# A mixture-of-experts block on one core: experts taken by rank of their class, scatter weights turned at an expert's head, expert outputs copied by two engines

## The chip, the core and the metric

The kernel runs on one core of one Trainium2 chip. TensorE does the matrix products, VectorE (DVE) and ScalarE (ACT) the work element by element, and SyncE (SP) issues the transfers that bring weights from HBM to the on-chip memory. The metric is the device time of one execution in microseconds (us), lower is better.

## The reference

The block has two layers of attention (four kinds of mixer) and a feed-forward part, for 256 tokens of width 1024, all in float32. The first layer's feed-forward part is dense. The second one's is a mixture of eight experts, and it is all that the change touches:

```python
logits = h @ w_router                       # 256 x 8
top_val, top_idx = lax.top_k(logits, 2)     # two experts for each token
gate = softmax(top_val)
for each expert e:                          # its tokens xb, on average 64 of them
    ys = (silu(xb @ w_gate[e]) * (xb @ w_up[e])) @ w_down[e]   # 1024 -> 3584 -> 1024
y[token] += gate * ys                       # each token sums its two experts
```

Each expert's three weight matrices hold 3 x 1024 x 3584 float32 values, 44.0 MB, and every expert's weights are read whole, however few tokens it has. How many tokens an expert has is known only once the kernel has computed the routing.

## The kernel before, in words

**Order of the whole.** The program runs layer 0 (attention, dense feed-forward), layer 1's attention, the routing, then the experts, then the last norm. Each engine has its own hand-written instruction stream, and they meet only at semaphores. The expert stage is a loop over `r` from 0 to 7 on TensorE, DVE and ACT; before the change, round `r` handles expert `r`.

**Classes.** An expert gets a class `n` by its token count: 1 up to 64 tokens, 2 up to 96, 3 up to 160, 4 above (`CAPS`, `UNITS`). The class decides how the tokens are cut: class 1 has one "half" unit of 64 tokens, class 2 adds a "quarter" unit of 32, class 3 has one "wide" unit of 128 and a quarter, class 4 two wide ones. All four bodies of code stand one after the other in the loop, and `class_of` loads the class into a register, by which a branch picks the body (lines 967 to 974).

**Steps.** An expert is worked in four steps (`ES`), each on a quarter of its 3584 hidden columns: the gate and up products (`hidden`, lines 826 and 830; `quarter`, line 841), SiLU on ACT (lines 1508, 1510), the product on DVE (line 1342), a transposition on TensorE (`turn_hidden`, lines 854 and 859), copied back by ACT (lines 1518, 1522), and the down product (`down`, lines 873 and 879), which adds up in four banks of the accumulation memory, 4 to 7.

**Weights.** A step's weights are 11.0 MB: four pieces of the gate matrix and four of the up matrix (896 KB, a twelfth of a step, each) and three of the down matrix. There is one buffer for a step. A piece of the next step may be loaded once the same piece of this step has been used (`room`, line 513; semaphores `g_used`, `u_used`, `d_used`). SP issues the pieces in a fixed order (lines 521 to 538), written out for all 32 steps, with the expert's number as a constant. In class 1 the gate pieces come free as the first products use them; in class 2 it is the quarter unit that frees gate and up pieces, and its down product that frees the down pieces.

**An expert's end.** Every token's gate value for this expert is spread on DVE into a matrix `selg` by slot (`scatter_weights`, line 1317). After the last step, TensorE turns it (line 954), DVE copies it to `selgT` (line 1350), ACT and DVE copy the expert's outputs out of banks 4 to 7 to `ys` (lines 1557 or 1559, 1356, 1360), and TensorE multiplies the two (`scatter`, line 962) back into banks 4 to 7. DVE adds these to the running sum `yacc` (line 1380), clears the banks (line 1324), and makes the next expert's `selg`. The next expert's tokens are copied to `xsT` (`window`, line 1312) while the last step still runs its down product. TensorE may run the next expert's gate and up products while DVE adds and clears, since they use banks 0 and 1, and waits for the clearing (`yzero_v`) only before the first down product.

Of the kernel before, what the change touches and what calls it, by code (L numbers as in the profile page):

```python
# [216 lines left out]
ADA_SPLIT = 6  # L217

# [54 lines left out]
def build(nc, x, c, w_ada, b_ada, g_mix, w_in, g_heads, w_out, g_ffn, w_ff_gate, w_ff_up, w_ff_down,  # L273
          w_router, w_exp_gate, w_exp_up, w_exp_down, g_final, ctab_in, btab_in, out):
    with ExitStack() as ctx:
# [78 lines left out]
        route = part(2 * (NE + 1)).rearrange("p (a r) -> p a r", a=2)  # L354
        wr = arena[:, ARENA - KC * NE:].rearrange("p (c e) -> p c e", c=KC)
        route_i = sb("route_i", [P, 2, NE + 1], I32)
# [12 lines left out]
        hsT = moe[:, 4 * EH:4 * EH + 2 * EW].rearrange("p (b n) -> p b n", b=2)  # L369

# [36 lines left out]
        selg_v, sgt_p, sgt_v = sem("scatter_weights"), sem("scatter_transposed"), sem("scatter_matrix")  # L407
# [57 lines left out]
        def _(sp):  # L465
# [55 lines left out]
            for J in range(NE * ES):  # L521
                e, j0 = J // ES, J % ES * EW
                for w, dst, at, full_w, used in ((w_exp_gate, eg, 0, full_g, g_used),
                                                 (w_exp_up, eu, KC * EW, full_u, u_used)):
                    for i in range(KP):
                        room(J, at + 2 * i * EW, at + 2 * (i + 1) * EW, used, KP * (J - 1) + i + 1)
                        sp.dma_start(dst[:, 2 * i:2 * i + 2, :],  # L527
                                     w[0, e, 2 * i * P:2 * (i + 1) * P, j0:j0 + EW].rearrange("(c p) n -> p c n", p=P))\
                            .then_inc(full_w[i], 16)
                for i in range(2):  # L530
# [3 lines left out]
                                 w_exp_down[0, e, r0:r0 + 3 * P, :].rearrange("(c p) n -> p c n", p=P)).then_inc(full_d[i], 16)  # L534
                room(J, TAIL - D, TAIL, d_used, 3 * J)
                for i in range(2):
                    r0 = j0 + i * EH + 3 * P
                    sp.dma_start(ed[64 * i:64 * i + 64, 6, :], w_exp_down[0, e, r0:r0 + 64, :]).then_inc(full_d[2], 16)
# [10 lines left out]
        def _(pe):  # L549
# [268 lines left out]
            def hidden(J, n, i, a, unit, c=0):  # L818
# [68 lines left out]
            def step(r, J, n):  # L887
# [3 lines left out]
                if n == 1:  # L891
                    hidden(J, n, 0, 0, A)
                    hidden(J, n, 0, 1, A)
                    turn_hidden(J, n, 0, "half", bank[3])
                    pe.wait_ge(yzero_v, r + 1)
                    down(J, n, 0, ALL, (0,))
                elif n == 2:
                    hidden(J, n, 0, 0, A)
                    hidden(J, n, 0, 1, A)
# [3 lines left out]
                    pe.wait_ge(yzero_v, r + 1)  # L903
# [6 lines left out]
                elif n == 3:  # L910
                    hidden(J, n, 0, 0, A, 0)
                    hidden(J, n, 0, 1, A, 0)
                    pe.wait_ge(esg_a, 4 * J + done(n, 0))
                    hidden(J, n, 1, 0, A, 1)
                    turn_hidden(J, n, 0, "wide", bank[3], 0)
                    hidden(J, n, 1, 1, A, 1)
# [3 lines left out]
                    pe.wait_ge(yzero_v, r + 1)  # L920
# [6 lines left out]
                else:  # L927
                    hidden(J, n, 0, 0, A, 0)
                    hidden(J, n, 0, 1, A, 0)
                    pe.wait_ge(esg_a, 4 * J + done(n, 0))  # L930
                    hidden(J, n, 1, 0, A, 1)
                    turn_hidden(J, n, 0, "wide", bank[2], 0)
                    hidden(J, n, 1, 1, A, 1)
                    pe.wait_ge(esg_a, 4 * J + done(n, 1))
                    hidden(J, n, 2, 0, B, 0)
                    turn_hidden(J, n, 1, "wide", bank[3], 1)
                    hidden(J, n, 2, 1, B, 0)
                    pe.wait_ge(esg_a, 4 * J + done(n, 2))
                    hidden(J, n, 3, 0, B, 1)
                    pe.wait_ge(et_a, 4 * J + done(n, 0))  # L940
                    turn_hidden(J, n, 2, "wide", bank[2], 0)
                    hidden(J, n, 3, 1, B, 1)
                    pe.wait_ge(yzero_v, r + 1)
# [3 lines left out]

            def scatter(r, n):

                tiles = range(2 if n > 2 else 1)  # L950
                pe.wait_ge(selg_v, r + 1)
                for q in tiles:
                    for b in range(2):
                        last = nc.tensor.transpose(bank[0][:, q * T + b * P:q * T + (b + 1) * P],
                                                   selg[:, b, q * P:(q + 1) * P], ident)
                last.then_inc(sgt_p, 1)
                pe.wait_ge(ys_v, r + 1)
                pe.wait_ge(ys_a, r + 1)
                for b in range(2):
                    for hf in range(2):  # L960
                        for q in tiles:
                            last = mm(bank[4 + 2 * b + hf][:, :], selgT[:, q, b * P:(b + 1) * P],  # L962
# [624 lines left out]
```

## Time and profile before

| | us |
|---|---|
| median of three runs (1771.41, 1781.99, 1783.42) | 1781.99 |
| the profiled execution's own time | 1774.51 |
| its span, first to last instruction | 1772.7 |
| TensorE busy in the span | 1594.6 (90%) |
| expert stage, first gate product to last down product | 749.6 to 1753.2 |

The profile is of one execution on the one core. TensorE's products take 90% of the span and the granted clock is 0.959 of full speed on average. The engines' busy shares are means over stages with different limits; in the expert stage both TensorE and the transfers are busy nearly all the time.

In the rows further down, a window gives its bounds, its length, the busy time and count of instructions of TensorE's products (PE), its weight loads (PEld), DVE, ACT and POOL, TensorE's granted clock as a share of 2.4 GHz, the busy share of the transfer engines and what they moved. A timeline row gives start, length, engine, line, operation, what is written and read, and in brackets the idle time before it and what ended it. "SPq" is SP's issue of transfers.

### The profile page before, as it was taken

How to read it: one execution, taken by the hardware profiler on the slowest of the kernel's cores; microseconds unless marked ns; L12 is line 12 of the kernel's file. 1: busy time of each engine (PE TensorE's matmuls, PEld its weight loads, DVE VectorE, ACT ScalarE, POOL GpSimd, SP SyncE). 2: the span in 40 equal slices, each digit the busy share in tenths (PEclk: the TensorE clock that was granted, in tenths of full speed). 3: DMA queues.
4: the chain of work that ended last, by engine and by line, in shares of the span. 5: the costliest groups of instructions: out<-in, count | busy, mean ns of one | idle time of the engine just before them, and what ended most of it. 6: DMA issues, size and time to landing. Idle time of an engine off the chain costs nothing.

```text
span 1772.7 us, 19682 instructions
## 1 busy us (share of the span) xinstructions
PE 1594.6 (90%) x8282; PEld 872.2 (49%) x8283; DVE 409.1 (23%) x867; ACT 226.2 (13%) x439; POOL 0.2 (0%) x4
## 2 busy tenths in 40 slices
PE   5999889999989998797597999999999998999975
PEld 5778658777658784432132333334444433333321
DVE  4265523323333633400101002002000110100103
ACT  1122210000011321110011011111011001111101
POOL 0000000000000000000000000000000000000000
PEclk9999899999989998799799999999999999999998
DMA  9955525665745440099999999897666599999995
GB/s 348 326 203 177 190 95 190 237 237 190 262 136 181 167 181 19 3 378 371 342 389 371 382 378 370 327 389 279 248 248 235 208 327 388 370 389 371 389 371 217
DMA packets 168108, 482.18 MB, mean 272 GB/s; under 512 B 10472, under 2 KB 20992, under 8 KB 167936
## 3 DMA queue, kind: packets, MB, share of 16 engines
q1 hardware_dynamic: 168064, 481.57, 74.3%
q8 instruction: 30, 0.49, 0.1%
q14 instruction: 14, 0.11, 0.0%
HBM read 480.49 MB, written 1.05 MB: 272 GB/s over the span
## 4 chain that ended last, share of the span: by engine, by line
PE 74%; SPq 8%; DVE 8%; DMA 6%; issue 3%; ACT 2%; DVEq 0%; ACTq 0%
PE bank L830 14%; PE bank L879 10%; PE bank L640 7%; SPq L527 6%; PE bank L841 6%; PE bank L777 6%; PE bank L826 6%; PE bank L791 4%; DMA ring<-in_w_exp_down 4%; DVE acc L1004 4%; PE bank L759 3%; PE bank L873 3%; PE bank L634 2%; PE bank L962 2%; SPq L533 1%
## 5 line engine op out<-in xcount | busy, mean ns | idle before, releaser
L830 PE MATMUL bank<-ring,hT 128*64 128x448 f32 x1792 | 353.8, 545 | 45.6 <-issue 19.3
L879 PE MATMUL bank<-ring,bt 128*32 128x256 f32 (+1 forms) x1680 | 239.9, 495 | 24.5 <-DMA ring<-in_w_exp_down 12.3
L830 PEld LDWEIGHTS bank<-ring,hT 128*64 128x64 f32 x1792 | 130.0, 137 | 265.9 <-issue 205.9
L1342 DVE TENSOR_TENSOR bt<-bt,bank 128x448 f32<-128x448 f32 (+1 forms) x52 | 32.4, 622 | 807.6 <-PE bank L830 555.0
L879 PEld LDWEIGHTS bank<-ring,bt 128*32 128x32 f32 (+1 forms) x1680 | 86.0, 125 | 160.5 <-issue 119.1
L777 PE MATMUL bank<-hT,ring 128*128 128x256 f32 x704 | 156.0, 383 | 1.2 <-DVE hT L1075 1.2
L640 PE MATMUL bank<-hT,ring 128*128 128x256 f32 x640 | 152.9, 396 | 2.3 <-ACT hT L1424 1.2
L777 PEld LDWEIGHTS bank<-hT,ring 128*128 128x128 f32 x704 | 134.6, 192 | 21.7 <-issue 1.9
L640 PEld LDWEIGHTS bank<-hT,ring 128*128 128x128 f32 x640 | 124.4, 198 | 23.4 <-DVE hT L1075 3.1
L1004 DVE SCALAR_TENSOR_TENSOR acc<-ring,cond,acc 128x512 f32<-128x512 f32 x160 | 120.3, 752 | 5.6
L841 PE MATMUL bank<-ring,hT 128*32 128x448 f32 x1024 | 102.9, 542 | 0.0
L826 PE MATMUL bank<-ring,hT 128*128 128x448 f32 x256 | 98.2, 542 | 0.0
L791 PE MATMUL bank<-ring,arena 128*128 128x512 f32 x176 | 76.7, 594 | 0.0
L1510 ACT ACT_TABLE_LOAD x32 | 41.1, 1283 | 249.5 <-PE bank L830 246.6
L826 PEld LDWEIGHTS bank<-ring,hT 128*128 128x128 f32 x256 | 48.1, 190 | 47.0 <-issue 47.0
L1522 ACT ACTIVATE bt<-bank 128x448 f32<-128x448 f32 (+1 forms) x44 | 21.0, 476 | 331.1 <-PE bank L859 331.1
L759 PE MATMUL bank<-ring,hT 128*128 128x512 f32 x128 | 59.2, 625 | 2.0 <-DVE hT L1072 2.0
L634 PE MATMUL bank<-ring,hT 128*128 128x256 f32 x256 | 57.1, 381 | 3.1 <-ACT arena L1444 3.1
L841 PEld LDWEIGHTS bank<-ring,hT 128*32 128x32 f32 x1024 | 30.0, 109 | 59.8 <-issue 58.9
L634 PEld LDWEIGHTS bank<-ring,hT 128*128 128x128 f32 x256 | 48.1, 190 | 10.8 <-issue 4.5
L791 PEld LDWEIGHTS bank<-ring,arena 128*128 128x128 f32 x176 | 33.1, 190 | 39.7 <-issue 39.7
L873 PE MATMUL bank<-ring,bt 128*128 128x512 f32 x112 | 50.2, 600 | 0.0
(204 smaller groups left out, 999.8 us busy)
## 6 DMA issues: line engine op xcount, KB each, us to landing
ring<-in_w_exp_gate SPq DMA_DIRECT2D x128, 896.0 KB, 10.4
ring<-in_w_exp_up SPq DMA_DIRECT2D x128, 896.0 KB, 15.1
ring<-in_w_exp_down SPq DMA_DIRECT2D x64, 1536.0 KB, 16.3
ring<-in_w_ada SPq DMA_DIRECT2D x24, 2048.0 KB, 10.4
ring<-in_w_in SPq DMA_DIRECT2D x10, 2048.0 KB, 11.1
ring<-in_w_exp_down SPq DMA_DIRECT2D x64, 256.0 KB, 16.8
ring<-in_w_ff_gate SPq DMA_DIRECT2D x5, 2048.0 KB, 18.6
ring<-in_w_ff_up SPq DMA_DIRECT2D x5, 2048.0 KB, 14.0
```

The lines of the kernel that those rows point to most:

```text
L527: sp.dma_start(dst[:, 2 * i:2 * i + 2, :], w[0, e, 2 * i * P:2 * (i + 1) * P, j0:j0 + EW].rearrange("(c p) n -> p c n", p=P))\
L634: last = mm(o[:, b * T:(b + 1) * T], hT[:, k, b * P:(b + 1) * P], w[:, k, :], start=(k == 0), stop=(k == KC - 1))
L640: last = mm(o[:, 0:T], w[:, k, t * P:(t + 1) * P], hT[:, k, :], start=(k == 0), stop=(k == KC - 1))
L759: last = mm(bank[4 + 2 * hf + b][:, :], hT[:, k, b * P:(b + 1) * P], w[:, k, :], start=(k == 0), stop=(k == KC - 1))
L777: last = mm(bank[n % 2][:, a * T:(a + 1) * T], w[a][:, k, t * P:(t + 1) * P], hT[:, k, :], start=(k == 0), stop=(k == KC - 1))
L791: last = mm(bank[4 + 2 * hf + b][:, :], ffT[:, (j - 1) % 2, r, b * P:(b + 1) * P], w[:, r, hf * CW:(hf + 1) * CW], start=(j == 1 and r == ...
L826: last = mm(o[:, 0:EH], xsT[:, k, t0:t0 + P], w[:, k, c * EH:(c + 1) * EH], start=(k == 0), stop=(k == KC - 1))
L830: last = mm(o[64 * c2:64 * c2 + 64, 0:EH], xsT[:, k, t0:t0 + 64], w[:, k, c2 * EH:(c2 + 1) * EH], start=(k == 0), stop=(k == KC - 1))
L841: last = mm(bank[2][32 * q:32 * q + 32, 0:EH], xsT[:, k, t0:t0 + 32], w[:, k, (q % 2) * EH:(q % 2 + 1) * EH], start=(k == 0), stop=(k == K ...
L873: last = mm(bank[4 + 2 * u + hf][:, :], hsT[:, u, t * P:(t + 1) * P], ed[:, t, hf * CW:(hf + 1) * CW], start=False, stop=True, skip_group_ ...
L879: last = mm(bank[4 + 2 * u][m * c:m * c + m, 0:D // parts], hsT[:, u, at_:at_ + m], ed[:, t, c * (D // parts):(c + 1) * (D // parts)], sta ...
L1004: ins = stt(acc[:, :], w[:, k, :], cond[:, k:k + 1], acc[:, :], ALU.mult, ALU.add)
```

## The change

The rounds no longer follow the experts' numbers. DVE computes a key for each expert, 16 times its class less its number, and adds 80 to expert 0's so that it stays first (the first step's weights are loaded before the routing is known). The eight keys are sorted downwards, so the list is: expert 0, then the largest class down to the smallest. The table `TURNS = (0, 1, 7, 2, 6, 3, 5, 4)` then deals the list out: after expert 0 the largest, the smallest, the second largest, the second smallest, and so on. `route_i` now has three rows: the expert of each round, its class, and each expert's first slot. SP, DVE and the others read the expert's number from it, so the addresses of the weight transfers come from a register.

The scatter matrix is turned at the expert's head and copied by ACT instead of DVE; DVE makes the next `selg` right after the next token window. At the expert's end ACT copies the left half of the output and DVE the right half, the scatter product works half by half, and its results go to banks 2, 3, 6 and 7. The wait for cleared banks stands earlier in each step.

```diff
+TURNS = (0, 1, 7, 2, 6, 3, 5, 4)
...
             for J in range(NE * ES):
-                e, j0 = J // ES, J % ES * EW
+                r, j0 = J // ES, J % ES * EW
+                if J == 0:
+                    e = 0
+                elif J % ES == 0:
+                    if r == 1:
+                        sp.wait_ge(route_v, 1)
+                    e = expert_of(sp, r)
...
             def hidden(r, J, n, i, a, unit, c=0):
...
+                    if i == 0 and a == 1 and k == 0:
+                        pe.wait_ge(sgt_a, r + 1)
...
                 elif n == 2:
...
+                    pe.wait_ge(yzero_v, r + 1)
                     quarter(B[1], range(0, 6))
                     turn_hidden(J, n, 0, "half", bank[3])
                     quarter(B[1], range(6, KC))
-                    pe.wait_ge(yzero_v, r + 1)
...
             def scatter(r, n):
 
                 tiles = range(2 if n > 2 else 1)
+                for hf in range(2):
+                    pe.wait_ge((ys_a, ys_v)[hf], r + 1)
+                    for b in range(2):
                         for q in tiles:
-                            last = mm(bank[4 + 2 * b + hf][:, :], selgT[:, q, b * P:(b + 1) * P],
+                            last = mm(bank[(2, 6)[hf] + b][:, :], selgT[:, q, b * P:(b + 1) * P],
...
             with pe.Fori(0, NE) as r:
+                pe.wait_ge(xsT_v, r + 1)
                 which = class_of(pe, r)
-                pe.wait_ge(xsT_v, r + 1)
                 for n in range(1, 5):
                     with pe.If(which == n):
+                        scatter_matrix(r, n)
                         with pe.Fori(0, ES) as s:
...
+            then(stt(rank[:, 0, :], total, float(2 * NE), ct[:, C_IOTA:C_IOTA + NE], ALU.mult, ALU.subtract))
+            then(ts(rank[:, 0, 0:1], rank[:, 0, 0:1], float(10 * NE), None, ALU.add))
+            then(nc.vector.max(rank[:, 1, :], rank[:, 0, :]))
+            then(nc.vector.max_index(topi[:, 0, :], rank[:, 1, :], rank[:, 0, :]))
...
+            for to, fro in enumerate(TURNS):
+                signal(nc.vector.tensor_copy(route[:, 0:2, to:to + 1], rank[:, :, fro:fro + 1]), dv)
...
             def expert_end(r, n):
 
                 window(r + 1)
-                tiles = 2 if n > 2 else 1
-                ve.wait_ge(sgt_p, r + 1)
-                last = nc.vector.tensor_copy(selgT[:, 0:tiles, :].rearrange("p q n -> p (q n)"), bank[0][:, 0:tiles * T])
...
+                scatter_weights(r + 1)
+                ve.wait_ge(d_used, 3 * ES * r + 3 * ES)
+                if n < 3:
+                    last = nc.vector.tensor_copy(ys[0:64, 0, CW:D], bank[4][64:P, :])
+                else:
+                    last = nc.vector.tensor_copy(ys[:, 0, CW:D], bank[5][:, :])
                 if n in (2, 3):
                     s0, q = (64, 0) if n == 2 else (0, 1)
-                    for c in range(4):
+                    for c in (2, 3):
```

**TensorE, the body of class 1, before:** its last down products, the turn of the scatter weights (`arena` holds `selg`, `ct` the identity), the scatter, and the next body's first product.

```order
L879 MATMUL bank4<-ring,bt 64x512
L972 REGISTER_ALU
L972 COMPARE_AND_BRANCH
L954 MATMUL bank0<-ct,arena 128x128 [waits scatter_weights]
L954 MATMUL bank0<-ct,arena 128x128
L962 MATMUL bank4<-arena 128x512 [waits expert_out_copied_a,expert_out_copied_v]
L962 MATMUL bank5<-arena 128x512
L962 MATMUL bank6<-arena 128x512
L962 MATMUL bank7<-arena 128x512
L971 UNCONDITIONAL_BRANCH
```

**The same body, changed,** from its head to the first up product.

```order
L994 COMPARE_AND_BRANCH
L974 MATMUL bank1<-ct,arena 128x128 [waits scatter_weights]
L974 MATMUL bank1<-ct,arena 128x128
L996 UNCONDITIONAL_BRANCH
L996 ISA
L851 MATMUL bank0<-ring,hT 64x448 [waits gate_in0]
...
L851 MATMUL bank1<-ring,hT 64x448 [waits scatter_matrix,up_in0]
```

The turn has moved from behind the last down product to before the first gate product, and the wait for the scatter weights with it.

**DVE before the loop, changed:** the first expert's token window, the clearing of banks 4 to 7, and the first scatter weights. The order of these is as it was.

```order
L1347 COPY hT<-ring 128x2048 [waits gathered_a,vector_chain]
L1360 MEMSET bank4 128x512
L1360 MEMSET bank5 128x512
L1360 MEMSET bank6 128x512
L1360 MEMSET bank7 128x512
L1353 TENSOR_SCALAR arena<-ct,arena 128x256 x2
L1402 MEMSET arena 128x2048
```

Nothing moved here, but the last row but one is what TensorE's turn at the head now waits for.

**SP, the first pieces of round 1, changed** (before, these are `L527 DMA` rows alone): the expert's number is loaded, and an instruction that forms the address stands before each gate transfer.

```order
L374 TENSOR_LOAD route_i [waits routed]
L374 ISA x2
L545 ISA [waits gate_pieces_used]
L545 DMA ring<-in_w_exp_gate 128x2x896
L545 ISA [waits gate_pieces_used]
L545 DMA ring<-in_w_exp_gate 128x2x896
...
L545 DMA ring<-in_w_exp_up 128x2x896 [waits up_pieces_used] x4
```

The transfers keep their order and sizes; the load stands once for each round from the second on.

## Rows read from the trace of the kernel before

**Rows 1.** Windows by expert: length, PE, PEld, DVE, ACT, POOL, clock, DMA share, GB/s.

```profile
749.62:869.87 120.25, 84.58 (x406) 31.57 (x407) 14.89 (x24) 10.67 (x14) 0.00 (x0) 0.92 1.00 363
869.87:973.06 103.19, 86.93 (x406) 32.41 (x407) 6.19 (x9) 11.95 (x15) 0.00 (x0) 0.96 0.99 365
973.06:1098.04 124.98, 122.72 (x915) 45.79 (x915) 13.52 (x24) 14.25 (x22) 0.00 (x0) 0.99 1.03 381
1098.04:1221.23 123.19, 120.94 (x916) 45.40 (x915) 13.49 (x24) 14.25 (x22) 0.00 (x0) 1.00 0.97 358
1221.23:1426.31 205.08, 202.68 (x937) 93.02 (x935) 16.19 (x29) 18.50 (x37) 0.00 (x0) 0.99 0.63 230
1426.31:1525.46 99.15, 86.16 (x408) 32.41 (x407) 9.34 (x16) 11.95 (x15) 0.00 (x0) 0.97 0.99 364
1525.46:1651.45 125.99, 123.05 (x915) 45.66 (x914) 13.52 (x24) 12.96 (x21) 0.00 (x0) 0.99 1.03 381
1651.45:1753.16 101.71, 83.79 (x397) 29.23 (x397) 6.85 (x12) 9.49 (x12) 0.00 (x0) 0.97 1.01 369
```

**Rows 2.** Timeline, TensorE: start, length, line; steps 3, 7, 23, 24, 31, last up piece.

```profile
832.51 1.72 PE L830 MATMUL bank<-ring,hT 128*64 128x448 f32 x8 [0.54 <-DMA ring<-in_w_exp_up]
...
953.66 1.72 PE L830 MATMUL bank<-ring,hT 128*64 128x448 f32 x8 [0.50 <-DMA ring<-in_w_exp_up]
...
1508.07 1.72 PE L830 MATMUL bank<-ring,hT 128*64 128x448 f32 x8 [0.54 <-DMA ring<-in_w_exp_up]
...
1537.10 1.72 PE L830 MATMUL bank<-ring,hT 128*64 128x448 f32 x8 [0.53 <-DMA ring<-in_w_exp_up]
...
1740.38 1.72 PE L830 MATMUL bank<-ring,hT 128*64 128x448 f32 x8 [0.53 <-DMA ring<-in_w_exp_up]
```

**Rows 3.** Timeline, TensorE, the first products of experts 1, 2 and 4.

```profile
869.87 14.59 PE L830 MATMUL bank<-ring,hT 128*64 128x448 f32 x64 [19.28 <-issue]
...
973.06 12.25 PE L830 MATMUL bank<-ring,hT 128*64 128x448 f32 x64
...
1221.23 4.30 PE L826 MATMUL bank<-ring,hT 128*128 128x448 f32 x11
```

**Rows 4.** Timeline, TensorE, the turn and scatter of experts 1, 2 and 4.

```profile
968.00 0.44 PE L954 MATMUL bank<-ct,arena 128*128 128x128 f32 x2
969.46 3.67 PE L962 MATMUL bank<-arena 128*128 128x512 f32 x8 [1.02 <-ACT arena L1557]
...
1090.02 0.44 PE L954 MATMUL bank<-ct,arena 128*128 128x128 f32 x2
1092.71 5.40 PE L962 MATMUL bank<-arena 128*128 128x512 f32 x8 [2.25 <-DVE arena L1356]
...
1414.73 0.66 PE L954 MATMUL bank<-ct,arena 128*128 128x128 f32 x4
1417.78 8.60 PE L962 MATMUL bank<-arena 128*128 128x512 f32 x16 [2.40 <-DVE arena L1356]
```

**Rows 5.** Timeline, DVE, the expert stage's start.

```profile
741.84 0.81 DVE L1303 TENSOR_SCALAR ring<-bank,acol,mcol 128x512 f32<-128x512 f32 x1 [2.62 <-PE bank L815]
...
747.87 1.23 DVE L1312 COPY hT<-ring 128x2048 f32<-128x2048 f32 x1 [1.78 <-ACT ring L1498]
...
751.21 0.60 DVE L1317 TENSOR_SCALAR arena<-ct,arena 128x256 f32<-128x256 f32 x2
```

**Rows 6.** Timeline, TensorE: expert 6's and expert 7's turn, behind their last down products.

```profile
1643.54 0.44 PE L954 MATMUL bank<-ct,arena 128*128 128x128 f32 x2
...
1753.16 0.44 PE L954 MATMUL bank<-ct,arena 128*128 128x128 f32 x2
```

**Rows 7.** Timeline, DVE, after the last expert.

```profile
1761.21 0.60 DVE L1317 TENSOR_SCALAR arena<-ct,arena 128x256 f32<-128x256 f32 x2
```

**Rows 8.** Timeline, SP's first four gate issues of step 1 (the length is theirs together).

```profile
751.38 4.88 SPq L527 DMA_DIRECT2D ring<-in_w_exp_gate  x4
```

**Rows 9.** Timeline, ACT: expert 1's output copies.

```profile
968.12 1.20 ACT L1557 ACTIVATE arena<-bank 64x512 f32<-64x512 f32 x2 [10.45 <-PE bank L879]
```

More of the change, by code:

```diff
@@ L369, in build, with expert_of, start_of @@
         hsT = moe[:, 4 * EH:4 * EH + 2 * EW].rearrange("p (b n) -> p b n", b=2)
+        def expert_of(eng, r, last=NE - 1):
+            return eng.value_load(route_i[0:1, 0, bass.ds(r, 1)], min_val=0, max_val=last)
+        def start_of(eng, e):
+            return eng.value_load(route_i[0:1, 2, bass.ds(e, 1)], min_val=0, max_val=2 * T)
         def class_of(eng, r):
@@ L1358, in expert_end @@
                 elif n == 4:
-                    for hf in range(2):
-                        last = nc.vector.tensor_copy(ys[:, 1, hf * CW:(hf + 1) * CW], bank[6 + hf][:, :])
+                    last = nc.vector.tensor_copy(ys[:, 1, CW:D], bank[7][:, :])
                 last.then_inc(ys_v, 1)
@@ L1375, in _ @@
                 ve.wait_ge(yacc_v, 4 * r + 1)
-                for b in range(2):
-                    for hf in range(2):
-                        ve.wait_ge(sct_p, 4 * r + 2 * b + hf + 1)
+                for hf in range(2):
+                    for b in range(2):
+                        ve.wait_ge(sct_p, 4 * r + 2 * hf + b + 1)
                         y_ = yacc[:, b, hf * CW:(hf + 1) * CW]
-                        tt(y_, y_, bank[4 + 2 * b + hf][:, :], ALU.add).then_inc(yacc_v, 1)
+                        tt(y_, y_, bank[(2, 6)[hf] + b][:, :], ALU.add).then_inc(yacc_v, 1)
                 ve.wait_ge(yacc_v, 4 * r + 5)
                 clear_banks()
-                scatter_weights(r + 1)
             ve.wait_ge(yacc_v, 4 * NE + 1)
@@ L1550, in step, with scatter_matrix @@
                     turned_hidden(J, n, 3, 1, 1, bank[3])
+            def scatter_matrix(r, n):
+                tiles = 2 if n > 2 else 1
+                ae.wait_ge(sgt_p, r + 1)
+                act(selgT[:, 0:tiles, :].rearrange("p q n -> p (q n)"), bank[1][:, 0:tiles * T], ACT.Copy).then_inc(sgt_a, 1)
             def expert_end(r, n):
                 ae.wait_ge(d_used, 3 * ES * r + 3 * ES)
-                for hf in range(2):
-                    if UNITS[n][0][0] == "half":
-                        ins = act(ys[0:64, 0, hf * CW:(hf + 1) * CW], bank[4][64 * hf:64 * hf + 64, :], ACT.Copy)
-                    else:
-                        ins = act(ys[:, 0, hf * CW:(hf + 1) * CW], bank[4 + hf][:, :], ACT.Copy)
+                if n < 3:
+                    ins = act(ys[0:64, 0, 0:CW], bank[4][0:64, :], ACT.Copy)
+                else:
+                    ins = act(ys[:, 0, 0:CW], bank[4][:, :], ACT.Copy)
+                if n in (2, 3):
+                    s0, q = (64, 0) if n == 2 else (0, 1)
+                    for c in (0, 1):
+                        ins = act(ys[s0:s0 + 32, q, c * T:(c + 1) * T], bank[6][32 * c:32 * c + 32, 0:T], ACT.Copy)
+                elif n == 4:
+                    ins = act(ys[:, 1, 0:CW], bank[6][:, :], ACT.Copy)
                 ins.then_inc(ys_a, 1)
```

90 lines of the change are left out of this document (48 added, 42 removed).

## The prediction

> **What bounds the kernel now.** I read the page's forty slices first: the change lies in the expert stage, 749.6 to 1753.2 us, and there both TensorE and the transfers are near full. So I cut that stage by expert and read clock and bandwidth in each window [rows 1]. Their boundaries are each expert's first gate product. TensorE's busy time and instruction count tell the classes: some 406 products are class 1 (experts 0, 1, 5, 7), some 915 class 2 (2, 3, 6), and expert 4, with 937 products in 205 us, is class 3. No class 4 occurs.
>
> Then the timeline, for what each class waits for. Class 2: 117.0 us lie between its first product at 973.06 [rows 3] and its turn at 1090.02 [rows 4], 29.24 a step, with TensorE busy for 122.7 of the window's 125.0 us. Class 3: (1414.73 - 1221.23) / 4 = 48.4 a step [rows 3, 4]. Class 1 waits for weights: the products on its last up pieces were released by transfers, in each of steps 3, 7, 23 and 31 [rows 2].
>
> The pace of the transfers is the number on which all hangs. Expert 5's last up piece (step 23) is used at 1508.07, expert 7's (step 31) at 1740.38: 232.31 us for 8 steps, **29.04 us a step**; step 23 to step 24 took 29.03 [rows 2]. Within these 8 steps lies all of expert 6, a class 2 with its end of 7.9 us (1643.54 [rows 6] to 1651.45 [rows 1]), and it cost the transfers nothing. A class 1 step needs far less of TensorE (about 86 us busy in an expert [rows 1]), so class 1 always gives back what its predecessor lost, up to one step's buffer. By the same measure, steps 3 to 7 took 121.15, which is 116.16 + 5.0 lost; steps 7 to 23 took 554.41, which is 464.6 + 89.8 lost. Expert 4 has 230 GB/s against 381 in class 2 [rows 1]: the loss is there. One thing more: a gap of 19.28 us before expert 1's first product, released by nothing the profile shows, and the window that holds it has the lowest clock of all, 0.92 [rows 1, 3].
>
> **The new order.** Expert 0 first; the list by class is 0, 4, 2, 3, 6, 1, 5, 7, and the deal makes it 0, 4, 7, 2, 5, 3, 1, 6: classes 1, 3, 1, 2, 1, 2, 1, 2. I sum by the last up pieces of the steps.
>
> *Start.* DVE makes the first scatter weights only after clearing the banks, at 751.21 to 751.81 [rows 5]. TensorE used to start at 749.62, 0.52 after the window's end (747.87 + 1.23); now it waits for 751.81, turns for 0.44 [rows 4], then starts, at about 752.8: **+3.2** (2.6 if the hand-over is free, 3.8 with a second one). Expert 0 ends bound by transfers, and step 1's are issued as step 0's pieces are used (751.38 [rows 8]), so all of it shifts. The added routing work is some 19 short DVE operations; the transfers' register loads wait for it but only from step 4. It delays the copies of the gathered tokens, and the third of these had 2.62 us of idle time before it [rows 5]; at 0.1 to 0.2 us an operation, 2 to 4 us in all, I take the delay as caught up there. If the cover were gone, up to 1 us shows.
>
> *The middle.* Before, steps 3 to 23 took 1508.07 - 832.51 = 675.6. After, the same number of steps is made of these. From step 3's last up piece to the next first product, 869.87 - 832.51 = 37.4 with the gap in it, plus the turn at the head, 0.5. Class 3, 205.1, plus 2.3 because the products behind the gap ran slow (14.59 against 12.25 [rows 3]), less what its end saves. From there as behind class 3 before, 1508.07 - 1426.31 = 81.8, to step 11. Then 12 steps at 29.04, 348.5, in which pairs 2, 1 follow each other as 6, 7 did.
>
> What the end saves: class 3's scatter starts 3.05 us after the turn's start, class 2's 2.69, class 1's 1.46 [rows 4]. In class 1 this is two ACT copies of 0.6 [rows 9] and hand-overs; now it is one, 0.9. In class 2 and 3 DVE's four quarter copies are halved between two engines and its copy of the matrix is gone, so 1.5. The scatter itself took 3.67 at full clock but 5.40 behind the idle 2.25 us, and 8.60 in class 3 for twice the work [rows 4]: with a shorter wait 3.7 and 7.3. Less the 0.5 at the next head, an end costs 0 less in class 1, 0.7 to 2.4 in class 2, and 2.1 in class 3 (bounds 0 and 3). But class 2's saving is hidden: the next expert waits for transfers. Middle: 37.4 + 0.5 + 205.1 + 2.3 - 2.1 + 81.8 + 348.5 = 673.5, **-2.1** (bounds -5 and +1).
>
> *The last eight steps* move at the pace: 0 change up to step 31's last up piece.
>
> *The last expert* is now class 2. Behind its last up piece class 1 had 1753.16 [rows 6] - 1740.38 = 12.8 to the last down product. Expert 6, class 2 behind class 1, had 1643.54 - 1537.10 = 106.4 from its first step's last up piece, which less three steps of 29.04 is 19.3: **+6.5**. No transfer is left to overlap with, so this is bare. Bounds 4, if the pace alone counts, and 9.
>
> *Behind it.* The last scatter weights, 0.60 [rows 7], are no longer made after the sum; two small copies come in: **-0.4**.
>
> Sum: 3.2 - 2.1 + 6.5 - 0.4 = **+7.2 us**. The earlier wait for cleared banks costs nothing: adding and clearing were over by 1761.21, 8.05 us behind expert 7's turn [rows 6, 7], while a next first product would come 5.06 behind the turn (968.00 to 973.06 [rows 3, 4]); so they end 3.0 us into products that last 12.25. Against the profiled execution's 1774.5 this gives 1781.7; that execution is 7.5 us below the median of 1782.0, against which it gives 1789.2. The four executions shown average 1777.8, which gives 1785.0. I say **1786**: no change that can be told, a change here being told from about 1%.
>
> **A rule against the trace.** The gap of 19.28 us comes once, at the first return to the loop's head; entering class 2's body at 973.06 and class 3's at 1221.23 for the first time cost no such gap [rows 3]. The Trainium skill's page "Runtime: NRT & Kernel Launch", section "Instruction fetch mechanics", says that fetching runs ahead only in sequence and that a taken branch outside the loaded window waits for a transfer of code. By it, classes 2 and 3 may have been free only because a neighbour ran before. The sum by that rule would carry a second gap, the first rival.
>
> **Rivals.** *1. A second gap (slower).* The old order entered the bodies in the sequence 1, 1, 2, 2, 3; the new one jumps from 1 to 3 at round 1. If what cost 19.28 recurs there, it is bare, since class 3 is bound by TensorE: up to +19.3, so 1805; with the transfers' queue already empty after the first gap it may be 3 to 10, so 1789 to 1796. It decides from 10 us on. For it: both gaps would be of one kind, a first arrival; against it: two first entries without one.
>
> *2. SP becomes the bound.* Issues take 4.88 / 4 = 1.22 us each [rows 8], a gate or up piece a twelfth of a step, has 29.04 / 12 = 2.42 of the pace. The loads and address instructions would have to double an issue before it shows; at 2.7 a piece, the 6 pieces with them add 1.7 a step, over 28 steps 47, though the queue's depth would hide part. I price it at +20, so 1806.
>
> *3. The gap goes (faster).* TensorE's stream around it has changed. If nothing of the 19.28 and the 2.3 is left, class 3 would start near 854 and reach its last up piece near 860, which lands at 832.5 + 3.2 + 29.0 = 864.7: 4 us given back, -17.6 in all, so 1768.
>
> *4. The order is not dealt as I read it,* and the experts stay as they were: then the start's +3.2 remains, and two class 2 ends and class 3's before the second stretch of waiting for transfers give back 3 to 7, so 1782.
>
> **Chances.** Forecast 0.63 (its own range 1773 to 1796), rival 1 0.16, rival 2 0.06, rival 3 0.12, rival 4 0.03. Below 1764 (faster by over 1%) lie a third of rival 3, with luck in the start, and the forecast's lower tail with the spread of executions: 0.11. Above 1800 lie half of rival 1, most of rival 2 and the upper tail: 0.19. Same: 0.70. The range from **1766 to 1803** leaves out the outer parts of rivals 1, 2 and 3.
>
> **What the profile of after would show.** Start: the first gate product at 752 to 753, behind the turn and released by DVE. Order: 937-product windows second, class 1 and 2 by turns behind it, the last window of class 2. Pace: 29.0 us a step from step 11 to 31, and class 1 still released by transfers at its last up pieces. Gap: 19 us before round 1's first product, none behind. Ends: the scatter 1.5 us or less behind the last down product and 3.7 long in class 2. End: 19 us from step 31's last up piece to the last down product. The forecast is wrong if the pace differs from 29.04 (SP, or fewer losses than I see), if class 3 takes anything but about 205, or if the gap moves.

## The result

| | before | changed |
|---|---|---|
| median, 11 runs each | 1772.06 us | 1790.72 us |
| lowest to highest | 1762.66 to 1786.89 | 1786.93 to 1794.12 |
| profiled execution | 1774.51 | 1789.97 |
| its span | 1772.7 | 1788.2 |

The ratio is 1.0094, with 1.0065 to 1.0123 as its interval: a small loss, real, and just inside the 1% that I had set as the limit of what can be told. Forecast were 1786 us in a range from 1766 to 1803. Against its own execution I had summed +7.2 us; the spans differ by 15.5. So half of the loss was not forecast. Where it came in is read from the changed kernel's timeline on TensorE, at the points that the prediction named (start, length, line, operation, and idle time before it with what released it).

```profile
752.57 0.69 PE L974 MATMUL bank<-ct,arena 128*128 128x128 f32 x2 [4.92 <-DVE arena L1353]
753.19 1.76 PE L851 MATMUL bank<-ring,hT 128*64 128x448 f32 x4
...
835.44 1.72 PE L851 MATMUL bank<-ring,hT 128*64 128x448 f32 x8 [0.54 <-DMA ring<-in_w_exp_up]
...
871.81 1.11 PE L974 MATMUL bank<-ct,arena 128*128 128x128 f32 x4 [19.67 <-issue]
...
1068.91 7.13 PE L985 MATMUL bank<-arena 128*128 128x512 f32 x16 [1.36 <-ACT arena L1603]
1075.88 0.38 PE L974 MATMUL bank<-ct,arena 128*128 128x128 f32 x2
...
1157.88 1.72 PE L851 MATMUL bank<-ring,hT 128*64 128x448 f32 x8 [0.54 <-DMA ring<-in_w_exp_up]
...
1187.02 1.72 PE L851 MATMUL bank<-ring,hT 128*64 128x448 f32 x8 [0.54 <-DMA ring<-in_w_exp_up]
...
1508.95 1.73 PE L851 MATMUL bank<-ring,hT 128*64 128x448 f32 x8 [0.37 <-DMA ring<-in_w_exp_up]
...
1689.67 1.72 PE L851 MATMUL bank<-ring,hT 128*64 128x448 f32 x8 [0.43 <-DMA ring<-in_w_exp_up]
...
1750.33 1.72 PE L851 MATMUL bank<-ring,hT 128*64 128x448 f32 x8 [0.53 <-DMA ring<-in_w_exp_up]
...
1766.78 2.34 PE L900 MATMUL bank<-ring,bt 128*32 128x256 f32 x40
1770.60 3.70 PE L985 MATMUL bank<-arena 128*128 128x512 f32 x8 [1.48 <-ACT arena L1603]
```

The rows with 835.44, 1157.88, 1508.95 and 1750.33 are the last up pieces of steps 3, 11, 23 and 31; those of before are in [rows 2]. Cut at them, the whole difference is laid out:

| stretch | before | changed | difference | forecast |
|---|---|---|---|---|
| up to step 3's last up piece | 832.51 | 835.44 | +2.9 | +3.2 |
| from there to step 23's | 675.56 | 673.51 | -2.1 | -2.1 |
| from there to step 31's | 232.31 | 241.38 | **+9.1** | 0 |
| from there to the last down product's end | 12.78 | 18.79 | +6.0 | +6.5 |
| behind it | 19.54 | 19.08 | -0.5 | -0.4 |
| sum | | | +15.5 | +7.2 |

One term failed, the last eight steps: they took 30.17 us each where 29.04 was forecast. The windows of this stretch and those before it show which resource slowed (length, the busy time of PE, PEld, DVE, ACT and POOL, clock, DMA share, GB/s).

```profile
753.19:872.92 119.73, 85.01 (x410) 29.79 (x410) 12.96 (x18) 11.74 (x15) 0.00 (x0) 0.91 0.98 366
872.92:1076.27 203.35, 201.99 (x936) 92.72 (x937) 13.11 (x22) 21.78 (x41) 0.00 (x0) 0.99 0.59 217
1187.02:1331.88 144.86, 140.61 (x1014) 51.97 (x1014) 13.71 (x23) 18.42 (x28) 0.00 (x0) 1.00 1.03 382
1331.88:1508.95 177.07, 156.18 (x985) 54.42 (x985) 12.85 (x21) 19.15 (x27) 0.00 (x0) 0.98 1.03 374
1508.95:1689.67 180.72, 153.55 (x868) 52.71 (x868) 20.34 (x34) 21.26 (x30) 0.00 (x0) 0.96 1.03 367
1689.67:1750.33 60.66, 59.36 (x452) 21.41 (x452) 2.49 (x4) 6.52 (x10) 0.00 (x0) 1.00 1.03 368
```

Three things stand here. Class 3 is second and takes 203 us. From step 12 the DMA share is 1.03 without a break: the transfer engines always have packets. And what they move falls in that stretch, from 382 to 367 GB/s; the kernel before had 379 in its last eight steps:

```profile
1508.07:1740.38 232.31, 210.88 (x1320) 76.49 (x1320) 22.86 (x40) 24.92 (x36) 0.00 (x0) 0.98 1.03 379
```

The fall is not even. Cut to single microseconds, the steps behind class 3 have 20 to 24 us at about 407 GB/s each and one slow stretch. Here is one of before, and then one of the changed kernel near its end.

```profile
1572.00:1573.00 1.00, 1.00 (x11) 0.31 (x3) 0.00 (x0) 0.00 (x0) 0.00 (x0) 1.00 1.10 340
1573.00:1574.00 1.00, 1.00 (x14) 0.48 (x16) 0.00 (x0) 0.50 (x1) 0.00 (x0) 1.00 1.00 221
...
1575.00:1576.00 1.00, 1.00 (x10) 0.40 (x8) 0.18 (x1) 0.54 (x1) 0.00 (x0) 1.00 0.98 195
1576.00:1577.00 1.00, 1.00 (x8) 0.37 (x6) 0.44 (x1) 0.00 (x0) 0.00 (x0) 1.00 0.98 244
1577.00:1578.00 1.00, 1.00 (x6) 0.29 (x4) 0.00 (x0) 0.00 (x0) 0.00 (x0) 1.00 1.03 405
```

```profile
1693.00:1694.00 1.00, 1.00 (x19) 0.28 (x11) 0.00 (x0) 0.00 (x0) 0.00 (x0) 1.00 1.05 234
1694.00:1695.00 1.00, 1.00 (x16) 0.38 (x12) 0.00 (x0) 0.00 (x0) 0.00 (x0) 1.00 1.04 223
...
1697.00:1698.00 1.00, 1.00 (x16) 0.26 (x8) 0.00 (x0) 0.38 (x1) 0.00 (x0) 1.00 1.12 236
...
1700.00:1701.00 1.00, 1.00 (x8) 0.30 (x6) 0.00 (x0) 0.00 (x0) 0.00 (x0) 1.00 0.99 235
1701.00:1702.00 1.00, 1.00 (x8) 0.42 (x6) 0.00 (x0) 0.00 (x0) 0.00 (x0) 1.00 1.01 351
1702.00:1703.00 1.00, 1.00 (x9) 0.20 (x3) 0.00 (x0) 0.00 (x0) 0.00 (x0) 1.00 1.03 412
```

The DMA share is the same in a slow microsecond as in a fast one: packets are in hand, and move at half to three quarters of the rate. I measure a slow stretch by the time lost against 407 GB/s, the sum of (407 - rate) / 407 over its microseconds under 375. Before it is 2.0 in the stretch shown. In the changed kernel it is 1.6 to 1.9 in the steps up to 1313 us, 2.2 to 2.7 between 1360 and 1510, and 2.7 to 3.3 from there on; 2.9 in the one shown.

### The profile page after: what moved, and what is told of

Its sections match the earlier page's. It is cut to its first block, busy times and chain, and to the rows that moved or that the text cites. A ratio compares the mean times of both kernels' runs of the same rounds, so it can differ in the third digit from the quotient of the medians.

```text
span 1788.2 us, 20354 instructions
## 1 busy us (share of the span) xinstructions
PE 1595.8 (89%) x8282; PEld 861.9 (48%) x8283; DVE 410.3 (23%) x876; ACT 237.5 (13%) x455; POOL 0.2 (0%) x4
## 4 chain that ended last, share of the span: by engine, by line
PE 65%; DMA 14%; SPq 8%; DVE 7%; issue 3%; ACT 2%; DVEq 0%; ACTq 0%
PE bank L851 9%; PE bank L900 8%; DMA ring<-in_w_exp_down 7%; PE bank L659 7%; DMA ring<-in_w_exp_up 6%; PE bank L862 6%; SPq L545 6%; PE bank L796 6%; PE bank L847 6%; PE bank L810 4%; DVE acc L1028 4%; PE bank L778 3%; PE bank L894 3%; PE bank L653 2%; PE bank L985 2%
## 5 line engine op out<-in xcount | busy, mean ns | idle before, releaser
L851 PEld LDWEIGHTS bank<-ring,hT 128*64 128x64 f32 x1792 | 121.8, 137 | 254.2 <-issue 174.9
L900 PEld LDWEIGHTS bank<-ring,bt 128*32 128x32 f32 (+1 forms) x1680 | 81.9, 125 | 179.3 <-issue 112.8
L796 PEld LDWEIGHTS bank<-hT,ring 128*128 128x128 f32 x704 | 134.6, 192 | 21.5 <-issue 1.9
## 6 DMA issues: line engine op xcount, KB each, us to landing
ring<-in_w_ff_gate SPq DMA_DIRECT2D x5, 2048.0 KB, 18.4
```

Source lines behind the costliest of these rows:

```text
L796: last = mm(bank[n % 2][:, a * T:(a + 1) * T], w[a][:, k, t * P:(t + 1) * P], hT[:, k, :], start=(k == 0), stop=(k == KC - 1))
L851: last = mm(o[64 * c2:64 * c2 + 64, 0:EH], xsT[:, k, t0:t0 + 64], w[:, k, c2 * EH:(c2 + 1) * EH], start=(k == 0), stop=(k == KC - 1))
L900: last = mm(bank[4 + 2 * u][m * c:m * c + m, 0:D // parts], hsT[:, u, at_:at_ + m], ed[:, t, c * (D // parts):(c + 1) * (D // parts)], sta ...
```

## The experiments

In each, the ratio is to the kernel before, measured beside the experiment; its median then lay between 1770.39 and 1780.23. My theory of the result was at first only that the changed order loses time in the transfers. Rivals were the transfers' addresses (now in registers), the copies and turns in their new places, and the spread of executions.

**Addresses or order.** The first experiment keeps the order and writes the experts' numbers as constants.

```diff
-                    if r == 1:
-                        sp.wait_ge(route_v, 1)
-                    e = expert_of(sp, r)
+                    e = (0, 4, 7, 2, 5, 3, 1, 6)[r]
...
-                    return w[0, bass.ds(e, 1), lo:lo + n, a:b].rearrange("e r n -> (e r) n")
+                    return w[0, e, lo:lo + n, a:b]
```

> The changed kernel, but SP's weight addresses are constants in the same order (experts 0, 4, 7, 2, 5, 3, 1, 6); no register load, no address instruction on SP. The changed kernel's pace from step 11 to step 31 was 29.62 us a step instead of 29.04, growing from 29.0 to 30.4, and each step's slow stretch of the transfers grew from 1.7 to 3.3 us lost. Theory A (it is the long stretch in which the transfers never pause, which the order makes): growth stays, 1787 to 1791 us. Rival B (the register addresses slow the transfers): pace back to 29.04, 1778 to 1780 us.

Measured: 1791.04 us, 1.0106 (1.0062 to 1.0151), span 1788.6. Nothing is gained. SP's rows show the same. The first four steps have constant addresses in every kernel, so a later step has to be compared: four gate issues of the changed kernel, with addresses from the register, and four of this one.

```profile
1190.55 5.76 SPq L545 DMA_DIRECT2D ring<-in_w_exp_gate  x4
```

```profile
1187.24 5.76 SPq L543 DMA_DIRECT2D ring<-in_w_exp_gate  x4
```

The register loads and address arithmetic cost nothing that shows; rival 2 of the prediction falls. The second experiment keeps all of the change but the order.

```diff
-            for to, fro in enumerate(TURNS):
-                signal(nc.vector.tensor_copy(route[:, 0:2, to:to + 1], rank[:, :, fro:fro + 1]), dv)
+            signal(nc.vector.tensor_copy(route[:, 0, 0:NE], ct[:, C_IOTA:C_IOTA + NE]), dv)
+            signal(nc.vector.tensor_copy(route[:, 1, 0:NE], total), dv)
```

> The changed kernel with the experts in their own order 0 to 7 (register addresses, head and end as changed). Theory A: the transfers pause in experts 2 to 4 as before, so the last 8 steps keep 29.0 us; start +3 to +4, class ends of experts 2 and 3 and 4 save 3 to 5: level with the kernel before, within 4 us. Rival B: the last 8 steps take 29.6 to 30.4, 5 to 11 us above the kernel before.

Measured: 1775.55 us, 0.9982 (0.9952 to 1.0012). All of the change but the order comes to nothing, and the order costs 15 us (1791.04 with constant addresses against 1775.55, measured side by side). Its profile (span 1774.5) divides the difference to the changed kernel. Its last up piece of step 31 and its last scatter:

```profile
1742.59 1.72 PE L851 MATMUL bank<-ring,hT 128*64 128x448 f32 x8 [0.52 <-DMA ring<-in_w_exp_up]
...
1756.94 3.70 PE L985 MATMUL bank<-arena 128*128 128x512 f32 x8 [0.68 <-ACT arena L1597]
```

The changed kernel has 20.27 between these two, this one 14.35: 5.9 us lie behind the last up piece, in the class of the last expert, and 7.7 ahead of it. Of these 7.7, 1.75 are there already at step 3's last up piece (833.69 against 835.44), which comes before the two orders part; 6.0 lie between it and step 31's. But it also warns: from step 23, at 1503.96, to 1742.59 it took 29.83 us a step, which is the pace that rival B named, with the time of theory A. So a kernel in the old order can be as slow there, and the 29.04 of before looks like a low draw. There is one profile of each, so this is inferred and not shown.

**Which order.** The next one begins 0, 2, 4 and ends with classes 2 and 1, by `TURNS = (0, 2, 1, 5, 3, 6, 4, 7)`.

> The changed kernel with another deal, TURNS = (0, 2, 1, 5, 3, 6, 4, 7): experts 0, 2, 4, 1, 3, 5, 6, 7, classes 1, 2, 3, 1, 2, 1, 2, 1, so that the last expert is class 1. The term for the last expert (6.5 us): from step 31's last up piece to the last down product 12.8 instead of 18.9. Expert 2 now works with full buffers, which loses some 8. Theory A: only 16 steps behind class 3 at the transfers' pace instead of 20, so less growth: 1783 to 1787 us. Rival B: pace as slow from the start on, 1788 to 1792.

Measured: 1785.41 us, 1.0072 (1.0042 to 1.0102), as theory A had it, 5.6 below the constant-address form of the change measured beside it. The short end comes back (last scatter 14.1 us behind step 31's last up piece, at 1749.64), and the other part doesn't: that piece comes only 0.7 us earlier than in the changed kernel. The transfers all but pause from 870 to 892 us (18.4 us lost by the measure above), which uses up what shorter slow stretches behind it save.

**The start.** The first scatter weights are made ahead of the first window and of the clearing:

```diff
+            scatter_weights(0)
             window(0)
             clear_banks()
-            scatter_weights(0)
```

> The changed kernel, but DVE makes the first expert's scatter weights before the token window and the clearing of the banks. TensorE's first gate product then starts 0.5 to 1 us behind the window's end instead of 3.4, and at full clock (12.25 instead of 13.5). All theories: 3 to 4.5 us less than the changed kernel, 1786 to 1788 us, if the start's term is bare; no change if the transfers hide it.

Measured: 1794.90 us (4 runs, 1788.14 to 1798.14), 1.0114 (1.0079 to 1.0148): a miss. On DVE, then on TensorE:

```profile
748.69 0.73 DVE L1353 TENSOR_SCALAR arena<-ct,arena 128x256 f32<-128x256 f32 x2 [1.79 <-ACT ring L1533]
749.34 1.22 DVE L1347 COPY hT<-ring 128x2048 f32<-128x2048 f32 x1
```

```profile
751.72 0.43 PE L974 MATMUL bank<-ct,arena 128*128 128x128 f32 x2 [3.95 <-issue]
752.09 1.31 PE L851 MATMUL bank<-ring,hT 128*64 128x448 f32 x4
```

The weights are ready at 749.4, yet the turn comes at 751.72, 1.16 us behind the end of the window copy, where the kernel before needed 0.52 from that end to its first product, and its wait is now called issue. In the code TensorE loads the class and branches only behind its wait for the window; I take it that this had lain hidden under the wait for the weights. The window copy itself ends 0.76 later than in the changed kernel, since the weights now stand before it. The first product came 1.1 us earlier (752.09 against 753.19), where the expectation gives 2.4 to 2.9, and nothing of it is left in the median.

**What the slow stretch is.** It comes once a step, and so do two transfers that cover only 64 partitions each, the halves of the last down rows (256 KB each, in a list of transfers of 896 and 1536 KB over 128 partitions). The first try makes them one transfer whose destination has 128 partitions and whose source is two separate blocks of 64 rows.

```diff
-                for i in range(2):
-                    r0 = j0 + i * EH + 3 * P
-                    sp.dma_start(ed[64 * i:64 * i + 64, 6, :], rows_of(w_exp_down, r0, 64, 0, D)).then_inc(full_d[2], 16)
+                sp.dma_start(ed[:, 6, :], tail_rows(w_exp_down, e, j0)).then_inc(full_d[2], 16)
...
+                return v.rearrange("e (a r) n -> (e a) r n", a=2)[:, 3 * P:EH, :]
```

> The changed kernel, but the last down piece of a step goes as one transfer over 128 partitions instead of two over 64 each (the same bytes; the wait counts 16 instead of 32 a step). Theory A1 (the slow stretch of each step, 1.7 to 3.3 us lost, is made by the two 64-partition transfers, and its growth is what the long stretch without a pause costs): the slow stretch goes, the pace falls to about 27.2 us a step, pairs of class 1 and 2 take about 217 instead of 232 to 240: 1790.7 becomes 1735 to 1750 us. Rival C (the slow stretch comes from something else, such as the 1536 KB down pieces): stays, 1788 to 1793 us.

Measured: 2079.74 us, 1.1684 (1.1615 to 1.1753), a miss by 330 us. The same edit gave 2059.83 on the kernel before (1.1570), 2062.00 on the old order (1.1586) and 2062.42 on the order that ends small (1.1596). In this kernel's timeline, and in one microsecond of such a wait:

```profile
1491.33 1.97 PE L902 MATMUL bank<-ring,bt 128*64 128x512 f32 x4 [10.91 <-DMA ring<-in_w_exp_down]
```

```profile
1511.00:1512.00 1.00, 0.40 (x4) 0.00 (x0) 0.45 (x1) 0.00 (x0) 0.00 (x0) 1.00 0.12 49
```

Each such piece is waited for some 11 us, and with it all behind it in the queue. The Trainium skill's page "DMA: Bandwidth & Descriptors", section "Rules for kernel authors", says that a slowest dimension of fewer than 16 elements confines a transfer to at most so many engines; here it has 2, and the trace agrees: the DMA share between 1508 and 1513 us is 0.11 to 0.19, near 2 of 16. The price is 280 to 300 us against the kernel before (1780.23 beside these), some 9 a step. These four runs say nothing of the slow stretch, since they put a larger one in its place.

So the piece has to stay a simple one. The next kernels read 128 consecutive rows instead, of which 64 are not the rows the reference takes: their output is not the reference's, and their time shows only what a simple transfer of the same bytes costs.

```diff
+                sp.dma_start(ed[:, 6, :], rows_of(w_exp_down, j0 + 3 * P, P, 0, D)).then_inc(full_d[2], 16)
```

> The changed kernel, the last down piece as one transfer of 128 rows that follow each other (of the right size, but 64 of the 128 rows are not the ones the product needs: the down product's last rows are wrong). The transfer over two separate row blocks ran 280 us slower, so it told nothing on the slow stretch; this one has the plain form of the other down pieces. Theory A1 (the 64-partition transfers make the slow stretch): the stretch goes, about 27.1 us a step, the three pairs of class 2 and 1 take 217 each instead of 232 to 240: 1725 to 1745 us. Rival C (it comes from something else): 1785 to 1793.

> The same last piece with the experts in their own order (the same rows are wrong). Theory A1: 1735 to 1750 us; the difference of the two orders, +15 us with 64-partition pieces, turns to between -15 and +3, since the new order's transfer-bound steps are then shortened most. Rival C: 1773 to 1778 us, difference still 15.

Measured: 1747.85 us with the new order, 0.9876 (0.9852 to 0.9900), and 1741.60 with the old, 0.9840 (0.9816 to 0.9863). The first is 3 us above its expected range, and the difference of the orders, +6.3, is above the -15 to +3 expected. In the steps bound by transfers the slow stretch is gone. A window, two last up pieces one step apart, and the last scatter, all of the new order:

```profile
1100.00:1170.00 70.00, 60.07 (x291) 20.52 (x289) 9.12 (x15) 9.93 (x13) 0.00 (x0) 1.00 1.03 407
```

```profile
1150.35 1.72 PE L849 MATMUL bank<-ring,hT 128*64 128x448 f32 x8 [0.55 <-DMA ring<-in_w_exp_up]
...
1177.40 1.72 PE L849 MATMUL bank<-ring,hT 128*64 128x448 f32 x8 [0.42 <-DMA ring<-in_w_exp_up]
...
1728.45 3.70 PE L983 MATMUL bank<-arena 128*128 128x512 f32 x8 [1.48 <-ACT arena L1601]
```

A step now moves in 27.05 us. And from slice 25 of 40 on, the page's row of GB/s, of the changed kernel and then of this one, shows the difference over the whole stream:

```profile
GB/s 350 319 197 180 188 94 188 235 235 188 289 140 165 177 153 12 19 384 381 204 246 246 242 216 354 392 375 387 379 375 385 363 382 359 380 356 377 360 371 142
```

```profile
GB/s 347 337 174 212 193 96 166 267 241 193 217 175 145 211 122 78 12 252 407 353 162 204 207 211 360 408 407 400 389 385 408 407 404 384 388 408 407 398 385 128
```

Two things follow. The slow stretch is made by the two 64-partition transfers; most of its microseconds moved 195 to 300 GB/s, against 407. The Trainium skill's page "SBUF — State Buffer", section "Door 1: The DMA port swizzle", says that a transfer to partitions 0 to 63 reaches only half of SBUF's 16 ports, as does one to 64 to 127, with some 218 GB/s at most. The lowest rows (195 to 244) lie at that rate, others between it and 407. But by it the two halves, 524 KB, would take an estimated 2.4 us instead of the 1.3 at 407, a loss of 1.1; the measured losses of 1.5 to 3.3 are larger, and the rule knows no growth. And without it the orders differ by 6.3 us (medians) where they differed by 15. Step 3's last up piece is at 832.04 in both, and their last scatters are at 1728.45 and 1722.01. That 6.4 is the size of the last expert's term; it wasn't divided further. A reservation: at 27 us a step, class 2 is bound by TensorE (29.2, [rows 3, 4]), so the transfers pause there, and an order that keeps them at work without a break would show less even if slow stretches were not the reason. The stretches that are left in the new order agree: at 1239 to 1241 us the DMA share is 0.59 to 0.71, so they are in the main pauses.

**Another queue.** On the kernel before, GpSimd issues the second half on its own queue, with its own semaphore.

```diff
+        @block.gpsimd
+        def _(gp):
...
+                r0 = j0 + EH + 3 * P
+                gp.dma_start(ed[64:P, 6, :], w_exp_down[0, e, r0:r0 + 64, :]).then_inc(full_p, 16)
```

> The kernel before, with the second of the two 64-partition pieces issued by GpSimd on its own queue, so that both halves of the partitions can be written at the same time. Theory A1: the slow stretch halves or goes, 1 to 2 us a step in the steps bound by transfers: 1755 to 1770 us. Rival C, or a queue of GpSimd's own that delays its piece: 1777 us or slower.

Measured: 1782.35 us, 1.0076 (1.0048 to 1.0104), 12 us above the kernel before, where theory A had 1755 to 1770. Each step now has two slow stretches, as at 1519 to 1523 (1.6 lost) and at 1531 to 1533 (0.6). The halves don't run side by side at full rate. The Trainium skill's page "DMA: Bandwidth & Descriptors", section "Rules for kernel authors", says of two transfers to the two partition halves that they serialize and aren't worth it. That the split over two queues gains nothing agrees.

**The end alone.** The last two experts are exchanged, `TURNS = (0, 1, 7, 2, 6, 3, 4, 5)`: class 2 comes seventh, class 1 last.

> The changed kernel with its last two experts exchanged, TURNS = (0, 1, 7, 2, 6, 3, 4, 5): experts 0, 4, 7, 2, 5, 3, 6, 1, classes 1, 3, 1, 2, 1, 2, 2, 1. All else as changed. The forecast's term for the last expert: from step 31's last up piece to the last down product 12.8 instead of 18.9 us. If the transfers stay the bound through the two class 2 experts, the whole 6.1 is gained: 1783 to 1787 us. Rival: two class 2 in a row fill the buffers, the transfers pause for 2 to 6 us, and the gain is 0 to 4: 1787 to 1791.

Measured: 1780.88 us over 12 runs, 1.0023 (0.9996 to 1.0049): 9.8 us below the changed kernel's median of the result, and more than expected. The kernel before stood at 1777.35 beside it and at 1772.06 in the result, so by the two ratios the gain is larger still. Its step 31 and its last scatter:

```profile
1748.15 1.72 PE L851 MATMUL bank<-ring,hT 128*64 128x448 f32 x8 [0.53 <-DMA ring<-in_w_exp_up]
...
1761.46 2.84 PE L985 MATMUL bank<-arena 128*128 128x512 f32 x6 [0.69 <-ACT arena L1597]
```

The end gives 7.0 (13.31 against 20.27), and step 31's last up piece comes 2.2 earlier. From step 3's last up piece, at 838.47 here, it is even 5.2 less (909.7 against 914.9). The slow stretches stay at 1.9 to 2.1 for the first 13 steps of the stream behind class 3, reach 2.4 before a pause of the transfers at 1548 to 1560, and are 1.5 to 2.3 behind it.

**How the loss grows, over all profiles.** The lost time by the same measure, summed over the 232 us that end at step 31's last up piece, and over the 232 before, where these lie in an unbroken stream:

| kernel | earlier 232 us | last 232 us |
|---|---|---|
| before | class 3 lies in it | 15.9 |
| old order, rest changed | class 3 lies in it | 18.5 |
| changed | 18.1 | 21.5 |
| the same, addresses constant | 19.5 | 20.2 |
| the same, weights early | 15.8 | 17.8 |
| ends small | 13.5 | 17.4 |
| last two exchanged | 16.4 | 18.7 |
| changed, 128 rows in one | 5.4 | 5.8 |

In all of the five with slow stretches and two such windows the later one loses more, by 0.7 to 3.9. But two of these sums hold a pause in the later window, where the DMA share fell to 0.13 or 0.14: with constant addresses 6.4 us were lost at 1659 to 1672, with the last two exchanged 4.9 at 1548 to 1559. With an ordinary stretch of 2.4 in its place neither loses more. So three kernels show the growth. Against it as a rule stand two readings more: with constant addresses, in the same order, the stretches begin at 2.2, reach 2.7 at 1394 us and fall to 2.0 at 1572, with no microsecond between under a DMA share of 0.67; and the old order with the rest changed has 1.8 falling to 1.5 from 904 to 1077 us, ahead of class 3, and 2.1 right behind it. The 15.9 of before is the least of its column, bar the kernel with 128 rows.

Nor is every step there bound by transfers. With constant addresses and with early weights, the last expert's first gate products follow each other by 29.3 us without a wait for weights (1710.55 and 1739.89; 1708.64 and 1737.94): its last steps go at TensorE's pace of class 2, 29.2 [rows 3, 4]. So a class 2 at the end can cost in two ways, and the transfers' loss in such a step costs nothing.

## Why the prediction was nearly right

*Start, +3.2 forecast, +2.9 measured.* The first gate product stood at 753.19, behind the turn and released by DVE, as foreseen. The scatter weights were made 0.7 later than reckoned, at 751.91, because TensorE's token products already began later by that, at 732.02 against 731.25, ahead of all that the change adds; the delay of the token copies was indeed caught up. So of the +2.9 some 2.2 are the change's own, and the nearness to 3.2 is in part luck.

*Middle, -2.1 forecast, -2.1 measured,* by luck, since two errors of 2.6 cancel. Steps 3 to 11 took 322.4 against 325.0 summed: class 3 came out at 203.35, not 205.3. The 12 steps behind it took 351.1, not 348.5, the first sign of the failing pace. The ends behaved as costed: a class 3 scatter of 7.13 after 1.36 idle (forecast 7.3 and 1.5), a class 2 scatter of 3.70 after 1.48. (By the prediction's own rows class 3's end saves 2.35, not the 2.1 in its sum.)

*The gap.* It stayed, 19.67 before 19.28 [rows 3], at the first return to the loop's head, now ahead of the turn in class 3's body. That body was being entered for the first time; whether it matters is seen by comparing the same gap in the old order with the rest changed, where class 1's body comes again, and in the order that ends small, where class 2's comes for the first time:

```profile
872.05 0.68 PE L974 MATMUL bank<-ct,arena 128*128 128x128 f32 x2 [19.25 <-issue]
```

```profile
872.19 0.68 PE L974 MATMUL bank<-ct,arena 128*128 128x128 f32 x2 [19.34 <-issue]
```

The gap is 19.0 to 20.1 us in all kernels with two small last pieces or one of 128 rows, whichever body follows, and none comes later; with the transfer over two row blocks it is 12.7 to 14.0, so its length hangs on the transfers too. Rivals 1 and 3 fall. The rule of the Trainium skill's page "Runtime: NRT & Kernel Launch", section "Instruction fetch mechanics", by which a first entry could wait for code, showed no price of its own for one. What the one gap is no run here shows. Rival 4 falls by the windows; its price of 1782 didn't follow from its own terms, which give some 1777 on the same base, and the old order with the rest changed measured 1775.55.

*The last eight steps, 0 forecast, +9.1 measured: the step that failed.* It said that they "move at the pace: 0 change". I had taken that pace from 8 steps of one execution, as a property of the bytes to be moved, and had not cut it to single microseconds. It is not: 27.05 is what the bytes take, and the rest is a slow stretch whose size differs between steps and between executions. In the last eight steps 23.5 us were lost by the measure above where before had 15.9, which is most of the 9.1. Two parts of the error can't be told apart. One is that before's profile may have been a low draw: the old order with all else changed took 29.83 a step here, without being slower in all. The other is that the new order runs 20 steps without a break in the transfers where the old one runs 12, and in the changed kernel's profile the slow stretches grow from 1.6 to 3.3 us along it. Shown is that the slow stretches hang on the last down piece going as two 64-partition transfers. That they grow along a stream was seen in three kernels and not in two others. Why the size changes, and whether a pause resets it, is open.

*The last expert, +6.5 forecast, +6.0 measured,* confirmed by exchanging the last two experts (7.0); the pair with 128 rows agrees (6.4 between the scatters). *Behind it* -0.4 forecast, -0.5 measured.

Of the 15 us that the order costs in the medians, some 6 are thus the class of the last expert. The rest lies ahead of it. The profiles show 6.0 of it behind step 3's last up piece, and it is gone where the last down piece is one transfer; how it divides between slower transfers and class 2 steps at TensorE's own pace was not shown.

## What to carry over

Dealing large and small units in turn gains nothing where the small ones already gave back what the large ones lost; look first at what the last unit leaves bare, and let a small one end. A pace read over a few steps of one execution is a draw, not a constant: divide it into the bytes' own time and what comes on top, and give the second part a range. A transfer over 64 of 128 partitions is the first thing to look for in a stream that has a full DMA share and less than its best GB/s.

## What the runs showed of the hardware

The microseconds around two 64-partition transfers of 256 KB run at 195 to 300 GB/s against 407, with the DMA share unchanged, and lose 1.5 to 3.3 us in a step bound by transfers. In all it is 29 us on the old order (1770.39 and 1741.60, measured side by side, with the rest changed in the second) and 43 between the medians of the new one, which were not measured side by side. With them the runs of the kernel before lie far apart (1762.66 to 1786.89 in 11 runs), those of the changed kernel less so (1786.93 to 1794.12 in 11); without them they lie close together (1745.90 to 1749.40, and 1739.78 to 1742.28, in 4 runs each). Not expected were the size of the loss, above what the halved rate explains, and that it changes along a stream. Whether it is the 64 partitions alone or also that there are two small transfers was not separated. No kernel here that computes the reference gets rid of the loss: one transfer over two separate row blocks costs 280 to 300 us more, and a second queue gains nothing. Register addresses for the transfers cost nothing that shows (four gate issues 5.76 us with and without them).
